# A deeper weight ring, and the late tiles in another part of SBUF

## The diff under test

The ring has eight buffers (the memory of the two comes from a smaller `dynamic_dma_scratch_size`), and four more laid over dead tiles: two of them, for q = 34 and 35, lie where the keys and values lay and wait for `ks_mm`. `gf`, `xres`, `res` and the split merged rows move from there to the memory of the triangular system, and SyncE issues `xres` and `gf` behind q = 49 and not behind q = 39, after waiting for `o_mm`. Four semaphores are merged into others to make room for those of the new buffers.

```diff
-RING = 6
+RING = 8
...
-MORE = {2 * G_BR - 4: RING, 2 * G_O: RING + 1}
+MORE = {2 * G_BR - 4: RING, 2 * G_BR + 2: RING + 2, 2 * G_BR + 3: RING + 3, 2 * G_O: RING + 1}
+Q_LATE = 2 * G_UP + 7
...
-        (kv, gf, xres, res, mgT_h, mgT_l) = overlay(
-            [("kv", [P, 2 * H, T])],
-            [("gf", [P, GRP]), ("xres", [P, D]), ("res", [P, D]), ("mgT_h", [P, KT, ROWS], F32R), ("mgT_l", [P, KT, ROWS], F32R)])
+        (kv, ring_k0, ring_k1) = overlay([("kv", [P, 2 * H, T])], [("ring_k0", [P, HALF_GRP]), ("ring_k1", [P, HALF_GRP])])
...
-            [("r32", [P, KT, ROWS])])
+            [("r32", [P, KT, ROWS]), ("gf", [P, GRP]), ("xres", [P, D]), ("res", [P, D]),
+             ("mgT_h", [P, KT, ROWS], F32R), ("mgT_l", [P, KT, ROWS], F32R)])
...
-        ring += [ring6, ring7]
+        ring += [ring_rows, ring_xw, ring_k0, ring_k1]
...
                 if q in MORE and BUFFER[q] == RING:
                     sp.wait_ge(sig["rows_mm"], NT)
+                elif q in MORE and BUFFER[q] == RING + 1:
+                    complete(sp, A_GATE + 5)
                 elif q in MORE:
-                    complete(sp, A_GATE + 5)
+                    sp.wait_ge(sig["ks_mm"], LAST)
...
-                if q == 2 * G_O + 1:
-                    sp.wait_ge(sig["ks_mm"], LAST)
+                if q == Q_LATE:
+                    sp.wait_ge(sig["o_mm"], 1)
                     sp.dma_start(xres[0:ROWS, :], xres_d).then_inc(sig["xres_in"], 16)
                     sp.dma_start(gf[:, :], gf_d).then_inc(sig["gf_in"], 16)
...
-                pe.wait_ge(sig["uo_ok"], m + 1)
-                pe.wait_ge(sig["uh_ok"], m + 1)
+                pe.wait_ge(sig["uo_ok"], 2 * m + 2)
...
-    nc = bacc.Bacc("TRN2", target_bir_lowering=False, num_devices=CORES)
+    nc = bacc.Bacc("TRN2", target_bir_lowering=False, num_devices=CORES, dynamic_dma_scratch_size=1024)
```

More of the change, by code:

```diff
@@ L130 @@
     "warm_ok": "zeros to warm up on", "v_chain": "VectorE's own: links of chains of small steps",
-    "xsq_pool": "squares by GpSimd", "xsq_act": "squares by ScalarE",
-    "xsum_pool": "first half's squares added", "xsum_ok": "all squares added to two tiles",
+    "xsq_pool": "squares by GpSimd, two, then their sum", "xsq_act": "squares by ScalarE",
+    "xsum_ok": "all squares added to two tiles",
     "rstat_mm": "column sums of squares", "diag_ok": "diagonal tiles of 1 / rms", "rown_mm": "row of 1 / rms", "xgh_ok": "high part of a block of input x gain", "xgl_ok": "its low part",
-    "xw_ok": "split input x gain, last chunk", "wsh_ok": "high part of the narrow weights", "ws2_ok": "their low part", "nar_mm": "narrow products, channel-major",
+    "xw_ok": "split input x gain, last chunk", "ws2_ok": "high part of the narrow weights, then their low part", "nar_mm": "narrow products, channel-major",
     "nar_ok": "their copy", "rh_ok": "half of 1 / rms of the last chunk",
@@ L160 @@
     "fqt_mm": "turned", "fqt_ok": "scaled copy",
-    "fc_ok": "forget tile of a head", "fcr_ok": "with the tiles before", "s_mm": "scores of a head", "msk_ok": "masked",
+    "fcr_ok": "forget tile of a head, then with the tiles before", "s_mm": "scores of a head", "msk_ok": "masked",
     "nmx_ok": "minus the row maximum", "exp_ok": "exp and row sum",
@@ L173 @@
     "rsum_mm": "those sums where the up projection's rows lie", "up_mm": "half of the rows of w_up of a pair of groups consumed",
-    "uo_ok": "own tokens of a pair copied, normed", "uh_ok": "tokens before them copied, normed",
+    "uo_ok": "own tokens of a pair copied, normed, then the tokens before them",
     "ut_mm": "four channel blocks turned", "uc0_ok": "two of the taps' products of a group", "ucp_ok": "the third (the bank is read)", "uc1_ok": "two taps added",
@@ L211, in build @@
         ws2 = sb("ws2", [P, KT, 2 * NARROW], F32R)
-        (xw_h, xw_l, ring7) = overlay([("xw_h", [P, KT, P], F32R), ("xw_l", [P, KT, P], F32R)], [("ring7", [P, HALF_GRP])])
+        (xw_h, xw_l, ring_xw) = overlay([("xw_h", [P, KT, P], F32R), ("xw_l", [P, KT, P], F32R)], [("ring_xw", [P, HALF_GRP])])
         col = sb("col", [P, 3, NT])
@@ L240, in build @@
         w_l += [w_l2, w_l3]
-        (sq, cy0, yq0, cy1, yq1, dec, kb, lt, olev1, _, xi, xt, olev0, _, at, r32) = overlay(
+        (sq, cy0, yq0, cy1, yq1, dec, kb, lt, olev1, _, xi, xt, olev0, _, at, r32, gf, xres, res, mgT_h, mgT_l) = overlay(
             [("sq", [P, H, T]), ("cy0", [P, T]), ("yq0", [P, T]), ("cy1", [P, T]), ("yq1", [P, T])],
@@ L245, in build @@
                                          ("olev0", 2), ("gap1", 2), ("at", H))],
-            [("r32", [P, KT, ROWS])])
+            [("r32", [P, KT, ROWS]), ("gf", [P, GRP]), ("xres", [P, D]), ("res", [P, D]),
+             ("mgT_h", [P, KT, ROWS], F32R), ("mgT_l", [P, KT, ROWS], F32R)])
         cy, yq, olev = (cy0, cy1), (yq0, yq1), (olev0, olev1)
-        (*rows_r, ring6) = overlay([(n, [P, H, P], F32R) for n in ("row_hi0", "row_hi1", "row_lo0", "row_lo1")],
-                                   [("ring6", [P, HALF_GRP])])
+        (*rows_r, ring_rows) = overlay([(n, [P, H, P], F32R) for n in ("row_hi0", "row_hi1", "row_lo0", "row_lo1")],
+                                   [("ring_rows", [P, HALF_GRP])])
         row_hi, row_lo = rows_r[:2], rows_r[2:]
-        ring += [ring6, ring7]
+        ring += [ring_rows, ring_xw, ring_k0, ring_k1]
         vb, ktok, state = (sb(n, [P, H, P]) for n in ("vb", "ktok", "state"))
@@ L536, in narrow_columns @@
             def narrow_columns():
-                pe.wait_ge(sig["ws2_ok"], 1)
+                pe.wait_ge(sig["ws2_ok"], 2)
                 for k in range(KT):
@@ L746, in go @@
                     pe.matmul(fb[0][:, :], fqT[:, h, :], fk[:, h, :], start=True, stop=False)
-                    pe.wait_ge(sig["fcr_ok"], h + 1)
+                    pe.wait_ge(sig["fcr_ok"], 2 * h + 2)
                     pe.matmul(fb[0][:, :], ones, fcr[:, :, :], start=False, stop=True).then_inc(sig["s_mm"], 1)
@@ L916, in _ @@
                 if m >= 2:
-                    pe.wait_ge(sig["uo_ok"], m - 1)
-                    pe.wait_ge(sig["uh_ok"], m - 1)
+                    pe.wait_ge(sig["uo_ok"], 2 * m - 2)
                 for k in range(KT):
@@ L1207, in u_copy @@
                 act.activation(u_halo[m % 2][:, 0:n // 2], gb[m % 2][:, 0:n // 2], ACT.Copy, scale=rfac[:, 1, 1:2])\
-                   .then_inc(sig["uh_ok"], 1)
+                   .then_inc(sig["uo_ok"], 1)
             def u_tanh(g):
@@ L1229, in _ @@
             pool.wait_ge(sig["xsq_pool"], 2)
-            pool.tensor_tensor(x_sq[:, 0:2, :], x_sq[:, 0:2, :], x_sq[:, 2:4, :], ALU.add).then_inc(sig["xsum_pool"], 1)
+            pool.tensor_tensor(x_sq[:, 0:2, :], x_sq[:, 0:2, :], x_sq[:, 2:4, :], ALU.add).then_inc(sig["xsq_pool"], 1)
             pool.wait_ge(sig["ws_in"], 16)
             high = ws2[:, :, 0:NARROW]
-            pool.tensor_copy(high, ws[:, :, :]).then_inc(sig["wsh_ok"], 1)
-            pool.wait_ge(sig["wsh_ok"], 1)
+            pool.tensor_copy(high, ws[:, :, :]).then_inc(sig["ws2_ok"], 1)
+            pool.wait_ge(sig["ws2_ok"], 1)
             pool.tensor_tensor(ws2[:, :, NARROW:], ws[:, :, :], high.bitcast(F32), ALU.subtract).then_inc(sig["ws2_ok"], 1)
@@ L1277, in go @@
                     pool.tensor_tensor(fcr[:, :, :], tiles(msk[:, M_TRI, :]), heads(fcols[:, h, 0:NT]), ALU.mult)\
-                        .then_inc(sig["fc_ok"], 1)
-                    pool.wait_ge(sig["fc_ok"], h + 1)
+                        .then_inc(sig["fcr_ok"], 1)
+                    pool.wait_ge(sig["fcr_ok"], 2 * h + 1)
                     pool.tensor_tensor(fcr[:, :, :], fcr[:, :, :], heads(fcols[:, h, NT:]), ALU.add)\
@@ L1374, in _ @@
             link(dve.tensor_tensor(x_sq[:, 4:6, :], x_sq[:, 4:6, :], x_sq[:, 6:8, :], ALU.add))
-            dve.wait_ge(sig["xsum_pool"], 1)
+            dve.wait_ge(sig["xsq_pool"], 3)
             dve.tensor_tensor(x_sq[:, 0:2, :], x_sq[:, 0:2, :], x_sq[:, 4:6, :], ALU.add).then_inc(sig["xsum_ok"], 1)
```

## The program it belongs to

```python
def hybrid_mixer(xn, ...):
    proj = xn @ w_in
    ...
    ya = oa.reshape(B, T, GDN_WIDTH) @ w_br_a
    yb = (b_gate * causal_dwconv(c_gate * h, conv_sc)) @ w_br_b
    yc = oc.reshape(B, T, FOX_WIDTH) @ w_br_c
    ...
    return (ga * ya + gb * yb + gcg * yc) @ w_o

def conv_glu_ffn(xn, w_up, conv_ffn, w_down):
    h = causal_dwconv(xn @ w_up, conv_ffn)
    gate, up = jnp.split(h, 2, axis=-1)
    return (jax.nn.silu(gate) * up) @ w_down

def reference(...):
    for l in range(DEPTH):
        h = h + hybrid_mixer(rmsnorm(h, norm1_g[l]), ...)
        h = h + conv_glu_ffn(rmsnorm(h, norm2_g[l]), ...)
    return rmsnorm(h, norm_f)
```

## The kernel as it stood

| | us |
|---|---|
| median of 3 runs | 415.4 (413.47 to 418.44) |
| the profiled execution | 415.76 |
| its span, slowest core | 414.0 (cores 409.3 to 414.0) |
| TensorE busy | 384.5 (93%) |
| VectorE busy | 269.8 (65%) |
| ScalarE busy | 161.6 (39%) |
| the stream's queue busy, share of 16 engines | 59.5% |

### One profiled run, no edit

The page is one execution under the profiler, slowest core; times in us unless marked ns, Lnnn a source line. Parts: engine busy times, 40 slices in busy tenths (PEclk is TensorE's granted clock), DMA queues, the critical chain, the costliest instruction groups (busy, mean ns, idle before and its releaser), DMA issues.

```text
span 414.0 us, 6332 instructions; the slowest of 8 cores (409.3 to 414.0 us)
## 1 busy us (share of the span) xinstructions
PE 384.5 (93%) x2388; PEld 265.6 (64%) x2388; DVE 269.8 (65%) x591; ACT 161.6 (39%) x332; POOL 65.2 (16%) x68
## 2 busy tenths in 40 slices
PE   6898999979999999999799889999999999999982
PEld 2665888768888888777587777785444444446320
DVE  2955899888468677898967978856565234434202
ACT  3711646233262445766657536751243110111000
POOL 2420011315502150043800213000000000000000
PEclk9598999989999999999989969999999999999997
DMA  7993522022053113656445763655999899999981
GB/s 197 316 340 140 184 103 85 18 101 71 32 183 123 30 74 103 211 197 203 173 148 199 295 196 108 217 192 184 296 358 348 301 322 325 339 345 341 341 315 25
DMA packets 13323, 83.61 MB, mean 202 GB/s; under 512 B 1579, under 2 KB 1963, under 8 KB 3821
## 3 DMA queue, kind: packets, MB, share of 16 engines
q1 hardware_dynamic: 13293, 83.21, 59.5%
HBM read 82.94 MB, written 0.26 MB: 201 GB/s over the span
## 4 chain that ended last, share of the span: by engine, by line
PE 64%; DVE 24%; DMA 5%; ACT 3%; issue 2%; SPq 0%; DVEq 0%; ACTq 0%
PE acc L936 10%; PE acc L508 5%; PE gb L940 5%; DVE w_l L1338 4%; PE acc L454 4%; DVE w_l L1345 4%; PE acc L456 4%; PE acc L484 4%; PE acc L455 4%; PE acc L485 4%; PE acc L486 4%; DMA ring<-wstream_in 3%; PE gb L654 3%; PE gb L671 2%; DMA x_in<-xT_in 2%
## 5 line engine op out<-in xcount | busy, mean ns | idle before, releaser
L974 ACT CAST w_h<-ring 128x512 fp32r<-128x512 f32 x144 | 86.8, 619 | 85.4 <-PE acc L456 39.5
L1338 DVE TENSOR_TENSOR w_l<-ring,w_h 128x512 fp32r<-128x512 f32 x72 | 54.1, 751 | 18.7 <-ACT w_h L974 18.2
L1345 DVE TENSOR_TENSOR w_l<-ring,w_h 128x512 fp32r<-128x512 f32 x72 | 54.2, 753 | 12.2 <-ACT w_h L974 12.1
L454 PE MATMUL acc<-xg_h,w_h 128*128 128x512 f32 x112 | 47.6, 425 | 2.1 <-DVE w_l L1338 2.1
L484 PE MATMUL acc<-w_h,xw_h 128*128 128x512 f32 x96 | 44.5, 463 | 4.4 <-DVE w_l L1338 4.4
L936 PE MATMUL acc<-ring,r 128*32 128x512 f32 (+1 forms) x384 | 46.9, 560 | 0.0
L1294 POOL TENSOR_TENSOR olev<-lt,msk 128x256 f32<-128x256 f32 x24 | 24.5, 1027 | 131.2 <-DVE lt L1499 80.2
L456 PE MATMUL acc<-xg_h,w_l 128*128 128x512 f32 x112 | 44.7, 399 | 0.0
L455 PE MATMUL acc<-xg_l,w_h 128*128 128x512 f32 x112 | 44.5, 397 | 0.0
L485 PE MATMUL acc<-w_l,xw_h 128*128 128x512 f32 x96 | 39.3, 409 | 0.0
L486 PE MATMUL acc<-w_h,xw_l 128*128 128x512 f32 x96 | 38.9, 405 | 0.0
(11 more groups left out here) (295 smaller groups left out, 648.1 us busy)
## 6 DMA issues: line engine op xcount, KB each, us to landing
ring<-wstream_in SPq DMA_DIRECT2D x74, 1024.0 KB, 8.7
x_in<-xT_in SPq DMA_DIRECT2D x4, 512.0 KB, 8.8
ring<-wstream_in SPq DMA_DIRECT2D x2, 512.0 KB, 9.2
msk<-masks_in SPq DMA_DIRECT2D x1, 832.0 KB, 9.5
cst<-consts_in SPq DMA_DIRECT2D x1, 384.0 KB, 12.4
xres<-xres_in SPq DMA_DIRECT2D x1, 264.0 KB
amask<-amask_in SPq DMA_DIRECT2D x1, 256.0 KB, 22.7
gf<-gf_in SPq DMA_DIRECT2D x1, 256.0 KB, 10.7
```

The costliest lines, as they stand in the source:

```text
L454: pe.matmul(o, wh, xh, start=start, stop=False)
L974: act.copy(w_h[place(p)][:, piece_half(hf)], piece_raw(p, hf)).then_inc(sig["hi_ok"], 1)
L1338: dve.tensor_tensor(w_l[place(p)][:, c], piece_raw(p, 0), w_h[place(p)][:, c].bitcast(F32), ALU.subtract)\
L1345: dve.tensor_tensor(w_l[place(p)][:, c], piece_raw(p, 1), w_h[place(p)][:, c].bitcast(F32), ALU.subtract)\
```

## On the chip

Change in run time: +2.6%.

| | before | after |
|---|---|---|
| median, us | 415.32 (413.47 to 418.44) | 425.84 (425.33 to 426.6) |
| ratio | | 1.0262, 95% interval 1.0233 to 1.0291 |
| spans of the eight cores, us | 409.3 to 414.0 | 418.9 to 424.0 |

The change costs 10.5 us. The ratio is worked out from the fast executions; the quotient of the two medians is 1.0253. The direction was forecast; the size was not, and the time lies above the range.

What follows compares the result with a forecast made beforehand. It took TensorE to bound the kernel from 282 us on, with the stream just beside it. TensorE's idle time of +6.5 us less 2.0 us from the buffers gave +4.5 us, or 419.9 us, between 415.3 and 424.0.

Steps and rivals of the forecast that it cites:

- That xres would come late, and from which event: Stream's queue: SyncE issues q = 49, then xres, only once q = 37, the last branch half, is consumed at 303.5 us.
- When xres would land: Queue after 304 us: the remaining 5.6 to 6.1 MB and xres need 17 us more, so xres lands at about 321 us.
- When xres is needed: Residual before the up projection: VectorE adds xres to the first half of w_o's product at 314.1 us.
- That idle time costs only itself: Before the up projection: TensorE idles about 6.5 us, which it can't make up; counted as +6.5 us.
- What the buffers give back: Last three halves of the down projection: more buffers hold more weights by then, giving back about 2.0 us at most.
- The prediction's way to the other side: Queue ahead of xres: xres overtakes the halves or they land faster, there by 314 us; only 2.0 us count, 413.4 us.

## Afterwards

### Why the prediction named the right wait and mis-sized it

**The main cause.** The one small load that the layer's residual needs was put last in a queue that had just been given 12.6 MB. In the changed kernel SyncE issued twelve halves of 1 MB from 279.9 us on and `xres` behind them at 302.2 us; VectorE was ready for it at 312.4 us and got it at 324.4 us, and TensorE stood idle for 12.4 us, in a stretch where every microsecond of it sets the end. On the eight cores the wait was 9.4 to 12.0 us, and the kernel took 425.84 us against 415.32. With all the new buffers kept and `xres` alone issued ahead of the burst, it took 414.36 us. With `xres` left where the change put it, but the buffer that comes free late given to q = 44 and not to q = 38, so that the halves before it went out earlier, it took 413.4 us. On one core followed from start to end (core 0), the wait added 11.7 us and the slower work behind it 1.8 us, and the buffers gave back 3.1 us.

**That xres would come late, and from which event: right.** The prediction said that `xres` can go out only once the last half branch is consumed, behind twelve halves, six of them sent at once. The trace shows these twelve, eight of them by 287 us.

**When xres would land: mis-sized, 321 us forecast, 324.4 us measured on the slowest core.** By 304.2 us the queue had moved 24.3 us x 288 GB/s = 7.0 MB, as reckoned. The 5.6 MB still ahead and `xres` (0.27 MB) were then given 17 us, which is 345 GB/s. The queue moved 326 GB/s from there on, at which they take 18.0 us, to 322.2 us: that is 1.2 us of the error. The other 2.2 us are a term that the sum did not have. The load moves in parts, and VectorE can start only when the last one has landed. The trace's records of single packets show it on this core: the 66 packets of `xres` start between 320.0 and 323.3 us, its parts are reported complete at eleven moments from 322.1 to 324.4 us, and by then all of `gf` (the final gain, 0.26 MB, issued right behind `xres`) and about 40 packets (0.3 MB) of the next half had moved as well.

**When xres is needed: mis-sized.** The forecast took 314.1 us from the core that was furthest behind in the profile. After the change the slowest core was ready at 312.4 us, and the others at 309.3 to 311.8 us. Both errors together make 3.4 + 1.7 us of the difference between the 6.9 us forecast (given as 6.5) and the 12.0 us measured. This wait is the term of the sum that was most mis-sized.

**That idle time costs only itself: wrong, and missing from the sum.** The forecast counted the pause of TensorE and nothing behind it. Before its pause, on the slowest core, TensorE ran at a granted clock of 1.00, which is 2.4 GHz; in the pause it fell to 0.50 (1.2 GHz), was still 0.50 from 327 to 329 us, with TensorE at work since 325.2 us, and 0.98 from 329 to 331 us. The matmuls of `w_o` took 0.63 us each instead of 0.39, and from the residual's sum to the first up matmul it was 3.9 us instead of 2.5. On core 0 that and a slower start of the up projection make 1.8 us, on the eight cores 1.7 to 2.6 us. With 24 matmuls of constants put into the wait TensorE was not idle, its clock stayed at 1.00, and from the residual's first matmul to the first up matmul each core took 1.7 us, where each took 3.2 us in the change. With 12 of them, on another chip, the cores that were idle for 0.5 and 1.3 us kept 1.00 and the 2.5 us, and one that was idle for 2.0 us fell to 0.50 and took 3.6 us. The Trainium skill, "TensorE: Matmul & The Clock Gate", Part 1, puts it so: "the default state is throttled, and activity releases the throttle"; the trace agrees, with 0.50 in the pause.

**What the buffers give back: mechanism right, size low.** The gain was to be the waits for weights at the end of the down projection. Forecast were 2.0 us, from a core that waited least at the end (23.6 us for the down projection, now 21.6). The slip in the working, 12.24 us for 56 matmuls read as 1.72 us for 8 and not 1.75, is worth under 0.1 us. The eight cores took 24.6 us on average, so the gain was 3.0 us. Part of it came from TensorE's pause, in which the stream ran on: with `xres` in time and the burst left, the down projection still took 22.6 us on average.

**The rest.** The prediction's way to the other side, that `xres` overtakes the halves ahead of it, did not come true in its own queue. Issued by ScalarE on its queue at the same moment it did in part: it was used without a wait at most 10.5 us after its issue, and the kernel took 414.45 us. The Trainium skill, "DMA: Bandwidth & Descriptors", Queues, rings and completion order, says that each DMA engine takes turns between the queues for which it has work, and takes the descriptors of one queue in order; both runs agree, with 22.1 us for `gf` behind the backlog in one queue and 12.4 us beside it in the other.

### What to carry to other kernels

When a ring is made deeper, follow every small load in the same queue again: what stands ahead of it grows by the new buffers, and its place in the queue, and not only the moment of its issue, says when it lands. Count the bytes issued from the last time the queue stood empty, divide by the rate that its slices show, add time for the parts that come last (2.2 us here), and compare with the earliest core's need, not the latest one's. And see where the queue stands still with buffers free: here one buffer whose memory came free late, given to q = 38, kept the queue empty for 20 us ahead of the burst, and giving it to a later half turned the whole change from +2.6% to -0.6%.

### What the runs showed of the hardware that was not expected

- A pause of 2.0 us of TensorE was followed, on one core, by a granted clock of 0.50 from 324 to 326 us, while cores with pauses of 0.5 and 1.3 us kept 1.00.
- A load of 66 rows landed in eleven parts. With the queue full, the first and the last of them were reported 2.3 us apart (322.1 and 324.4 us).
- One fp32 matmul of 128x128 by 512 columns took 20.76 / 24 = 0.865 us in a row; it stands as two instructions in the profile (48 for 24), and reading the count as matmuls gives half of it.
- The queue moved only 288 GB/s in the first 24 us of the burst, idle start included, and 326 GB/s in the 20 us behind it.
